# Gated delta-net core: the decay gates' subtraction and clamp move from GpSimd to VectorE, and the exponentials are issued earlier on ScalarE

## The diff under test

The subtraction and the mask of `dt` (the function `gate`) leave GpSimd's list and enter VectorE's. The mask is applied with a minimum in place of an addition, and its constant is NEG = -30000 in place of -1e9. In VectorE's list the gate of direction 0 of the next pair stands behind level 4 and that of direction 1 behind level 6. In ScalarE's list the exponential of direction 0's `dt` moves ahead of the level-6 gathers, and both `decays` of the next pair move from the end of the pair to just behind these gathers. The semaphore `taken` is dropped; at the start VectorE interleaves the first two gates with its evictions of the transposes.

```diff
-         "neg_f": np.where(row <= col, 0.0, -1e9), "neg_b": np.where(row >= col, 0.0, -1e9),
+         "neg_f": np.where(row <= col, 0.0, NEG), "neg_b": np.where(row >= col, 0.0, NEG),
...
@@ scalar
                     for u in range(2):
                         gather_b(p, u, 6)
+                    if more:
+                        differences(p + 1, 0)
                     for u in range(2):
                         gather_x(p, u, 6)
                     if more:
-                        differences(p + 1, 0)
+                        for u in range(2):
+                            decays(p + 1, u)
                     for u in range(2):
                         act.wait_ge(s["x"], 8 * p + 6 + u + 1)
                         act.activation(buf[u]["xs"], X[u], ACT.Copy).then_inc(s["xs"], 1)
...
                         for u in range(2):
                             gather_x(p + 1, u, 4)
-                        for u in range(2):
-                            decays(p + 1, u)
@@ gpsimd
-                def gate(p, u):
-                    ...
                 pool.memset(S, 0.0).then_inc(s["zero"], 1)
-                pool.wait_ge(taken, 1)
                 for u in range(2):
-                    gate(0, u)
                     weigh_gram(0, u)
...
                     if p + 1 < len(pairs):
                         for u in range(2):
-                            gate(p + 1, u)
                             weigh_gram(p + 1, u)
@@ vector
+                def gate(p, u):
+
+                    st, g = pairs[p]
+                    dve.wait_ge(gate_in[u], 16 * (p + 1))
+                    if p >= 1:
+                        dve.wait_ge(s["beta"], 2 * (p - 1) + u + 1)
+                        if seen(p - 1):
+                            dve.wait_ge(s["pt"], scored(p - 1, u))
+                    self.dve.after(dve, dve.tensor_tensor(buf[u]["dt"], gates[u], col(self.gate_sum, u, g, order[u][st]),
+                                                          ALU.subtract))
+                    dve.tensor_tensor(buf[u]["dt"], buf[u]["dt"], neg[u], ALU.min).then_inc(s["min"], 1)
...
-                dve.tensor_copy(self.gate_sum, self.sum_part).then_inc(taken, 1)
-                for n in range(0, 6, 2):
-                    keep(n)
+                self.dve.after(dve, dve.tensor_copy(self.gate_sum, self.sum_part))
+                keep(0)
+                gate(0, 0)
+                keep(2)
+                keep(4)
+                gate(0, 1)
...
                         if l == 4:
                             kept(p, 1)
                             kept(p, 0)
+                            if more:
+                                gate(p + 1, 0)
                         elif l == 5:
                             remainder(p, 1)
                             remainder(p, 0)
+                        elif more:
+                            gate(p + 1, 1)
```

More of the change, by code:

```diff
@@ L1152, in gdn_core @@
         turned, kept_even, kept_odd = self.sem("kv_turned"), self.sem("kv_kept"), self.sem("kv_kept_odd")
-        taken, grown_done, sums_done = self.sem("gate_sums_taken"), self.sem("gate_sums_grown"), self.sem("gate_factors")
+        grown_done, sums_done = self.sem("gate_sums_grown"), self.sem("gate_factors")
         gram_stored, start_stored = [self.sem(f"gram_stored{i}") for i in range(3)], self.sem("start_stored")
```

## The program it belongs to

```python
def gated_delta_chunked(q, k, v, beta, g, s0):
    incl, strict = tri_masks()
    gc = jnp.cumsum(g, axis=-1)
    decay = jnp.exp(jnp.where(incl, gc[..., :, None] - gc[..., None, :], -jnp.inf))
    kk = jnp.einsum("nbhid,nbhjd->nbhij", k, k)
    a_mat = jnp.where(strict, beta[..., :, None] * kk * decay, 0.0) + jnp.eye(CHUNK, dtype=kk.dtype)
    ...
    sol = lax.linalg.triangular_solve(a_mat, rhs, left_side=True, lower=True, unit_diagonal=True)
    qk = jnp.einsum("nbhid,nbhjd->nbhij", q, k) * decay
    q_dec = q * jnp.exp(gc)[..., None]
    k_dec = k * jnp.exp(gc[..., -1:] - gc)[..., None]
    ...
    def step(s, xs):
        qd, kd, u_c, w_c, qk_c, al = xs
        v_new = u_c - jnp.einsum("bhck,bhkv->bhcv", w_c, s)
        o = jnp.einsum("bhck,bhkv->bhcv", qd, s) + jnp.einsum("bhij,bhjv->bhiv", qk_c, v_new)
        s = s * al[..., None, None] + jnp.einsum("bhck,bhcv->bhkv", kd, v_new)
        return s, o
```

## Where the time went without the edit

| what | before |
|---|---|
| time, median of 3 runs | 2710.55 us |
| profiled execution: its own time / its span | 2710.55 us / 2708.8 us |
| busy over the whole span: PE, PEld, DVE, ACT, POOL | 2482.6, 1600.3, 1468.0, 571.5, 235.4 us |
| pairs of the core: first level-4 product, last | 384.6 us, 596.2 us |
| POOL subtraction L1463, x24, median of one | 1041 ns |
| POOL mask L1465, x24, median of one | 1278 ns |
| DVE multiply L1510, x24, median of one (maximum) | 694 ns (1559 ns) |

### Profiler output for the unedited kernel

How to read it: one execution, slowest core, us unless ns; L and a number is a source line. 1 busy time by engine, 2 the same in 40 slices (tenths; PEclk the granted TensorE clock), 3 DMA queues, 4 the chain that set the end, 5 groups by cost and what they waited for, 6 DMA issues and landing times. The chain is left out here.

```text
span 2708.8 us, 32817 instructions
## 1 busy us (share of the span) xinstructions
PE 2482.6 (92%) x12134; PEld 1600.3 (59%) x12134; DVE 1468.0 (54%) x2956; ACT 571.5 (21%) x1196; POOL 235.4 (9%) x215
## 2 busy tenths in 40 slices
PE   5999869999999999797897999998998997999998
PEld 3888759993888888586543333332786553333332
DVE  4877556666788877675441333345555541333334
ACT  3223246661110100122211000001123311000000
POOL 1000236750000000001000000000000000000000
PEclk8999979999999999898899999999999999999999
DMA  9331544427454376331259999998221159999998
GB/s 394 128 105 59 142 99 125 114 83 287 156 182 163 129 253 217 103 125 39 104 235 418 420 419 419 419 420 331 102 78 47 69 230 419 419 419 419 419 419 349
DMA packets 177819, 641.91 MB, mean 237 GB/s; under 512 B 40864, under 2 KB 72176, under 8 KB 127728
## 3 DMA queue, kind: packets, MB, share of 16 engines
q1 hardware_dynamic: 168976, 611.19, 58.9%
q0 software_dynamic: 6080, 22.10, 2.1%
q10 hardware_dynamic: 2592, 6.39, 0.6%
HBM read 619.78 MB, written 19.83 MB: 236 GB/s over the span
## 5 line engine op out<-in xcount | busy, mean ns | idle before, releaser
L536 PE MATMUL bank<-arena 128*128 128x256 f32 x1776 | 416.9, 389 | 39.7 <-DVE arena L621 20.7
L3469 PE MATMUL bank<-arena 128*32 128x512 f32 (+2 forms) x2048 | 405.4, 608 | 33.2 <-DMA arena<-in_w 20.5
L536 PEld LDWEIGHTS bank<-arena 128*128 128x128 f32 x1776 | 341.7, 194 | 111.5 <-issue 35.0
L3469 PEld LDWEIGHTS bank<-arena 128*32 128x32 f32 (+2 forms) x2048 | 134.6, 131 | 278.6 <-issue 267.8
L3497 PE MATMUL bank<-arena 128*32 128x512 f32 (+2 forms) x1024 | 211.0, 636 | 34.4 <-DMA arena<-in_w 32.1
L3511 PE MATMUL bank<-arena 128*128 128x512 f32 x448 | 219.7, 614 | 5.4 <-DVE arena L3632 1.8
L272 PE MATMUL bank<-arena 128*128 128x512 f32 (+1 forms) x608 | 211.6, 503 | 1.3 <-PEq L2908 1.3
L3646 DVE SCALAR_TENSOR_TENSOR arena<-bank,arena 128x512 f32<-128x512 f32 x224 | 168.2, 751 | 74.1 <-PE bank L3511 62.1
L3497 PEld LDWEIGHTS bank<-arena 128*32 128x32 f32 (+2 forms) x1024 | 69.5, 136 | 171.5 <-issue 166.9
L272 PEld LDWEIGHTS bank<-arena 128*128 128x128 f32 x608 | 114.3, 189 | 94.9 <-issue 87.8
L3511 PEld LDWEIGHTS bank<-arena 128*128 128x128 f32 x448 | 71.4, 188 | 151.5 <-DVE arena L3646 90.0
(11 more groups left out here) (513 smaller groups left out, 3647.1 us busy)
## 6 DMA issues: line engine op xcount, KB each, us to landing
arena<-in_w SPq DMA_DIRECT2D x384, 1024.0 KB, 24.6
arena<-in_dense SPq DMA_DIRECT2D x180, 512.0 KB, 4.6
arena<-in_mods SPq DMA_DIRECT2D x128, 512.0 KB, 4.7
arena<-core_rows SPq DMA_DIRECT2D x48, 256.0 KB, 4.0
core_starts<-arena POOLq DMA_DIRECT2D x12, 516.0 KB, 14.4
arena<-core_grams SPq DMA_DIRECT2D x24, 256.0 KB, 5.8
arena<-core_starts SPq DMA_DIRECT2D x24, 256.0 KB, 6.9
arena<-in_xT SPq DMA_DIRECT2D x2, 2048.0 KB, 10.5
```

What stands on the lines that cost most here:

```text
L536: mm = pe.matmul(out, w[:, k, :], x[:, k, :], start=(k == 0), stop=(k == K1 - 1))
L3469: mm = pe.matmul(self.bank[2 + t][part, :], xT[i % 2][:, 2 * q + k, part], w[j][:, k, t, :], start=(q == 0 and k == 0), stop=(q == 3 and k ...
```

## A guess before measuring

TensorE was taken to bound the core from its fifth pair on. Late pairs +11, first four +3, start -2 gave +12 us, taken as +10 on 2708.8; forecast 2720.5 us, range 2709 to 2728.

## Timing with the edit

Run time went up by 0.8%.

The kernel became slower: 2729.14 us (median of 4 runs, 2724.29 to 2733.78) against 2710.17 us. The medians lie 19 us apart; the ratio is 1.008 with a 95% interval of 1.0065 to 1.0094, so some 22 us (18 to 25). On a second chip it was 1.0075 (1.0061 to 1.0088). The prediction said 2720.5 us, with a range to 2728, so the measured time lies above the range.

A forecast was written before the change was run, and what follows sets the result against it.

The forecast's parts named there:

- Main cause: Core, before the level-5 evictions: GpSimd's multiply holds VectorE's two direction-0 gate operations, delaying TensorE's product; forecast 2720.5 us.
- the size per late pair: Pairs 5 to 11, level 5: the matmul after the eviction pair starts about 1.6 us late, 7 x 1.6 = 11 us.
- The slack of 0.9 us: Level 5: eviction copy ends at 553.81 us, the matmul needing it starts at 554.71, so 0.9 us of slack.
- The 2 us taken off because some collisions might miss: Whole core: the sum of +12 us was taken as +10, as some VectorE-GpSimd collisions may miss.
- VectorE's plain work in that place: Ahead of the level-5 evictions: unhindered, two gate operations take 2 x 0.7 = 1.4 us, 0.5 over the slack.
- The prediction's way to the other side: VectorE meets no lock, TensorE's queue absorbs 0.5 us; start gain and early tenths remain: 2707 us; no separate chance given.
- The first four pairs: Pairs 1 to 4 of the core: more slack, so they lose perhaps 0.7 us each, 3 us together.
- The start: Start of the core: ScalarE waited 2.80 us for the gate; with VectorE doing it about 2 us come back.
- ScalarE's new order frees nothing that shows in the time: Core: ScalarE only feeds TensorE, so its earlier decays and exponentials free nothing; no size.
- The gate of direction 1 behind level 6 costs nothing: After level 6: the other two gate operations delay only a multiply that has microseconds of room; no loss counted.
- The sum: Whole core: late pairs +11, first four pairs +3, start -2, together +12 us, taken as +10.

## Afterwards

### Why the time went up by twice what was predicted

- **Main cause, right in kind.** The kernel became slower because VectorE's subtraction and minimum for direction 0 were held up by GpSimd's multiplies just ahead of VectorE's level-5 evictions, the copies of TensorE's results that TensorE's next product waits for. The prediction said this. In the last six pairs the two operations took 1.78 and 1.41 us instead of 0.69 each, and TensorE stood 2.16 us before its next product, 1.57 us in the fifth pair. With nothing changed but a wait that keeps GpSimd's two multiplies behind these operations, the slowdown fell from 0.8% to 0.19%. With the operations moved behind level 6 it fell to 0.02%, within noise. The Trainium skill, SBUF — State Buffer, section Who interferes with whom, states that a VectorE instruction with two SBUF inputs contends with a GpSimd instruction that reads SBUF. The trace agrees, 0.69 against 1.78 us, and VectorE's evictions, which take at most one input from SBUF, keep their 0.41 to 0.42 us beside GpSimd.
- **The step that failed: the size per late pair.** The prediction put it at 1.6 us, times seven. It counted one GpSimd multiply of 1.28 us beside the two operations, so about 2.7 us from the end of the multiply ahead of them to the end of the minimum, whether the subtraction came ahead of GpSimd's multiply or behind it. In the trace that stretch is 3.36 us (570.12 to 573.48): GpSimd started 0.04 us ahead of the subtraction, the subtraction was held by that multiply and the minimum by GpSimd's next one, so two GpSimd operations were in the way instead of one. That is 0.7 us more. The slack of 0.9 us was also too large by 0.14: that long passes between the end of the copy (574.15) and the start of the product that waits for it (574.29). The wait made the pair grow by 2.40 us in each of the last six pairs and by 1.80 in the fifth: 16.2 us in place of 11. The 2 us taken off because some collisions might miss were wrong too: in pairs 2 to 11 the two operations were held every time.
- **The step that was missing: TensorE's clock.** The sum priced the wait alone. Behind the 2.16 us standstill the granted clock was 0.66 over the next 4.7 us, groups of four matmul instructions took 1.06 instead of 0.61 us, and four of the last six pairs lost another 1.56 us, 6.2 us in all. With eight products that nothing reads put into the wait, TensorE's next real product came as late as without them, but the clock stayed at 1.00 behind it and all six pairs took 21.76 us, in both executions profiled. The Trainium skill, TensorE: Matmul & The Clock Gate, section Part 1: The HAM clock gate, says that the gate follows how busy the array has lately been. The filled wait agrees.
- **VectorE's plain work in that place: right.** The prediction had 1.4 us of work exceed the slack by 0.5 us if nothing held it up. With GpSimd kept out of the way the late pairs took 0.58 us more than before, and the kernel 2711.97 us beside 2707.16. The prediction's way to the other side, 2707 us if nothing held VectorE up, did not come about even then.
- **The first four pairs: smaller than said.** They were given 0.7 us each. In the second to fourth the two operations were held too (1.13 and 1.42 us), but the pair lost 0.4 us (16.9 against 16.5). In the first they were not held (0.68 and 0.69 us). It came out 1.1 us shorter; its clock stood at 0.88 before and 1.00 after, and in a later execution with the same work in this pair it took 18.05 us at a clock of 0.89, so the gain is the clock's and not the change's.
- **The start: not shown.** About 2 us were to come back where ScalarE had waited 2.80 us for GpSimd's gate. The stretch from the first transpose to the first level-4 product went from 20.7 to 19.3 us, but took 22.3 us in a second execution of the same changed kernel. In both TensorE now waited for VectorE's evictions behind the gates, 2.26 us in the one and 3.38 in the other. No run separates these waits from the granted clock, which was 0.83 in this stretch before, and 0.91 and 0.85 after.
- **ScalarE's new order frees nothing that shows in the time: right.** With that order undone the kernel took 2733.46 us, no less than with it; the late pairs had the same two lengths.
- **The gate of direction 1 behind level 6 costs nothing: right.** With both gates there the pairs had their old 16.5 and 19.36 us.
- **The sum.** By the trace the pairs of the core give 6 x 2.40 + 1.8 (the wait) + 6.2 (the clock) + 1.2 (pairs 2 to 4) - 1.1 (the first) = +22.5 us, the start -1.4. The profiled span grew by 20.5; the core began 2.4 us later, ahead of anything changed, and the rest came out 3.1 us shorter, which is within what executions of the kernel before differ among themselves (2702.65 to 2711.58 us).

### What to carry to other kernels

Moving work from an engine with room to another with room is free only where the receiving engine isn't about to release the bottleneck: the same 2.8 us of VectorE per pair cost some 20 us with half of them ahead of an eviction, and nothing with all of them behind level 6. When two-input SBUF operations of VectorE stand beside GpSimd's, count the GpSimd operations that can get in between each of them, and take the worse order where the starts lie within a tenth of a us. And when a change makes a full TensorE stand still, price not only the wait but also the products behind it at half the clock.

### What was not expected of the hardware

A standstill of 2.16 us was enough for the granted clock to fall, though not each time: in the profiled executions four of six equal waits were followed by products at 1.06 instead of 0.61 us per group, and two were not. The pattern was the same in two executions of the changed kernel, and with ScalarE's order undone it was a different one, again with four of six. What decides between them stays open. Behind the 1.57 us wait of the fifth pair the groups took 0.61 us, and the 0.34 us waits that were left when GpSimd kept out cost no pair a second loss: all took 19.94 us.
